# One block for preparation, scan and finish of a hybrid attention and RWKV-7 layer on eight cores

### Which function is being tuned?

```python
# x (1, 1024, 1024), c (1, 1024), all float32
mod = silu(c) @ w_ada + b_ada                     # w_ada (1024, 3072)
shift, scale, gate = split(mod, 3)
h = rms_norm(x, g_pre) * (1 + scale) + shift
q, k, v, g_att, rwkv_in, g_rwkv = split(h @ w_in)
y_att = axial_gqa_attention(q, k, v)              # 8 query heads, 2 key heads, head size 64, softmax over 1024 keys
r, kr, vr, wd, ad = split(centered_shift(rwkv_in, taps))
# RWKV-7, 8 heads, one scan forward and one backward, y summed over both:
#   S = S * w_t - (S kk_t) akk_t^T + v_t k_t^T ;  y_t = S r_t
y_rwkv = group_norm(y) * gn_w + gn_b + bonus
mixed = concat(y_att * silu(g_att), y_rwkv * silu(g_rwkv))
x = x + gate * rms_norm(mixed @ w_out, g_post)
```

### Which lines change?

The barriers in the second half go: `rest` now holds one block, in which each engine runs the preparation with attention, then the ticks, then the end of the finish. Step 6 is prepared in the part with attention, and steps 7 to 11 come two ticks earlier. The finish's loads, its sums for the first three pairs and seven of its eight row groups of w_out are put into ticks. In the projection w_ada's rows are taken in two groups of 256 columns where they were taken in four of 128, and the first two blocks of slot 0 stand ahead of the last rows of part 1. The diff, cut to its core:

```diff
@@ project, TensorE
-                    for j, rows in enumerate(groups):
-                        n = HALF // PARTS
-                        m = pe.matmul(PS[rows, 6, part * n:(part + 1) * n], CB[:, k], WA[part * KD + k][:, j * n:(j + 1) * n],
+                    for j, rows in enumerate(groups[0:2]):
+                        m = pe.matmul(PS[rows, 6, of_part(part)], CB[:, k], WA[part * KD + k][:, j * COLS_OF_PART:(j + 1) * COLS_OF_PART],
                                       start=(k == 0), stop=(k == KD - 1))
...
-                for row in range(KD):
+                for row in range(KD - 2):
                     modulation_rows(1, row)
+                slot(0, [0])
+                modulation_rows(1, KD - 2)
+                slot(0, [1])
+                modulation_rows(1, KD - 1)
                 modulations_turned(1)
-                for part in range(2):
-                    blocks = [(n, k) for n in range(2) for k in range(part * K_OF_PART, (part + 1) * K_OF_PART)]
+                for part, blocks in enumerate((((1, 0), (1, 1)), ((0, 2), (0, 3), (1, 2), (1, 3)))):
@@ rest
-        prepare_and_attend(nc, sem, g, m, keys)
-        release_semaphores()
...
-        scan(nc, sem, g, m, keys, w_out)
-        release_semaphores()
...
-        finish_layer(nc, sem, g, m, gate_sums, x_own, b_gate, g_post, out)
+        R = Prepare(nc, sem, g, m, keys)
+        A = Attention(sem, g, m, R)
+        C = Scan(sem, g, m, R, A)
+        F = Finish(sem, g, m, R, A, C, gate_sums, x_own, w_out, b_gate, g_post, out)
+        with nc.Block() as block:
...
+            def _(pool):
+                A.pads(pool)
+                for p in range(PAIRS):
+                    R.substitute(pool, p, 0, 31)
...
+            def _(dve):
+                A.vector(dve)
+                C.vector(dve, F)
+                F.end_vector(dve)
...
+            def _(pe):
+                A.tensor(pe)
+                C.tensor(pe, F)
+                F.end_tensor(pe)
@@ attention, VectorE, after steps 0 to 5
         R.blocks_turned(dve, 1)
+        R.scaled_keys(dve, last)
         finish(1)
@@ the ticks
-STEPS_AT = {3: 6, 6: 7, 8: 8, 11: 9, 14: 10, 17: 11}
-FIRST_STEP, FIRST_RATES_AT = 6, 0
-CENTRED_AT = {1: 6, 4: 7, 7: 8, 9: 9, 12: 10, 15: 11}
-BY_DECAYS_AT = {2: 6, 5: 7, 10: 9, 13: 10, 16: 11}
-TURNED_AFTER = {7: ((1, 0),), 17: ((2, 0), (2, 1)), 28: ((3, 0),)}
-TURNED_BEFORE = {9: ((1, 1),), 29: ((3, 1),)}
-BLOCKS_TURNED_AT = {9: 2, 18: 3}
+STEPS_AT = {1: 6, 4: 7, 6: 8, 9: 9, 12: 10, 15: 11}
+CENTRED_AT = {2: 7, 5: 8, 7: 9, 10: 10, 13: 11}
+BY_DECAYS_AT = {3: 7, 8: 9, 11: 10, 14: 11}
+TURNED_AFTER = {7: ((1, 0),), 17: ((2, 0), (2, 1))}
+TURNED_BEFORE = {9: ((1, 1),), 30: ((3, 0), (3, 1))}
+BLOCKS_TURNED_AT = {7: 2, 16: 3}
+GATE_TANH_AT, GATE_SUMS_AT, BONUS_AT, POST_SCALE_AT = 17, 20, 22, 42
+ADDED_PAIRS_AT = {24: (0, 1), 34: (2,)}
+MEANS_AT = {26: (0, 1), 36: (2,)}
+CENTRED_PAIRS_AT = {26: (0, 1), 36: (2,)}
+VARIANCES_AT = {28: (0, 1), 38: (2,)}
+NORMED_PAIRS_AT = {28: (0, 1), 38: (2,)}
+ROWS_AT = {25: (0,), 26: (1,), 27: (2,), 29: (3,), 30: (4, 5), 41: (6,)}
@@ the ticks, TensorE
         for t in range(TIMES):
             i = STEPS_AT.get(t)
+            F.tick_tensor(pe, t)
@@ class Finish
+    def project(self, pe, k):
...
+        pe.wait_ge(self.s_wo[k], 16)
+        mixed = self.g["GA"][:, k] if k < PAIRS else self.MR[:, k - PAIRS]
+        for h in range(2):
+            last = pe.matmul(PS[:, h, :], mixed, m["WO"][k][:, h * HALF:(h + 1) * HALF], start=(k == 0), stop=(k == KD - 1))
...
+    def tick_tensor(self, pe, t):
+        if t == GATE_SUMS_AT:
...
+            for h in range(2):
+                last = pe.matmul(PS[:, 2 + h, :], m["ONES"], m["GSUM"][:, h * HALF:(h + 1) * HALF], start=True, stop=True)
...
+        for p in MEANS_AT.get(t, ()):
+            self.means(pe, p)
+        for p in VARIANCES_AT.get(t, ()):
+            self.variances(pe, p)
+        for k in ROWS_AT.get(t, ()):
+            self.project(pe, k)
+
+    def end_tensor(self, pe):
+        self.means(pe, PAIRS - 1)
+        self.variances(pe, PAIRS - 1)
+        self.project(pe, KD - 1)
+
+    def end_vector(self, dve):
+        self.directions(dve, PAIRS - 1)
+        self.centred(dve, PAIRS - 1)
+        self.normed(dve, PAIRS - 1)
...
```

More of the change, by code:

```diff
@@ L688, in modulations_turned @@
                     pe.wait_ge(s_ident, 16)
-                    for j in range(4 * part // PARTS, 4 * (part + 1) // PARTS):
-                        m = pe.transpose(PS[:, 7, j * P:(j + 1) * P], MODS[:, j * P:(j + 1) * P], cst("ident"))
+                    for b in range(K_OF_PART):
+                        columns = MODS[0:HD, of_part(part)][:, b * P:(b + 1) * P]
+                        m = pe.transpose(PS[:, 7, part * P + b * HD:part * P + (b + 1) * HD], columns, cst("ident")[0:HD, 0:HD])
                     m.then_inc(p_mod, 1)
@@ L847, in rest @@
-        finish_layer(nc, sem, g, m, gate_sums, x_own, b_gate, g_post, out)
+        with ExitStack() as attention:
+            m["DGM"] = attention.enter_context(nc.sbuf_tensor("DGM", [P, PAIRS * CH], F32R))
+            m["ONE"] = attention.enter_context(nc.sbuf_tensor("ONE", [P, P], F32R))
+            m["MX"] = attention.enter_context(nc.sbuf_tensor("MX", [P, 2], F32))
+        m["S"], m["SN"] = sb("S", [P, OTHERS, HD]), sb("SN", [P, OTHERS + 1, HD])
+        split.close()
+        m["PLACE"] = st.enter_context(nc.sbuf_tensor("PLACE", [P, 4 * KD * P], F32, side="right"))
@@ new lines, in rest, with _ @@
+        R = Prepare(nc, sem, g, m, keys)
[3 more added lines that the diff above has]
+        with nc.Block() as block:
+            @block.sync
+            def _(sp):
+                for i in range(PAIRS * NSTEP):
+                    R.load(sp, i)
+                F.loads(sp)
+                F.stores(sp)
+            @block.gpsimd
+            def _(pool):
+                A.pads(pool)
+                for p in range(PAIRS):
+                    R.substitute(pool, p, 0, 31)
+            @block.scalar
+            def _(act):
+                A.scalar(act)
+                C.scalar(act, F)
+                F.end_scalar(act)
+            @block.vector
+            def _(dve):
+                A.vector(dve)
+                C.vector(dve, F)
+                F.end_vector(dve)
+            @block.tensor
+            def _(pe):
+                A.tensor(pe)
+                C.tensor(pe, F)
+                F.end_tensor(pe)
@@ L908, in decays_summed @@
     def decays_summed(self, dve, i):
-        m, k = self.m, i - self.first
+        m, k = self.m, i
         TW, FF = m["TW"][:, :], m["FF"][:, :]
@@ L947, in keys_by_rates @@
     def keys_by_rates(self, dve, i):
-        m, u, k = self.m, i % 2, i - self.first
+        m, u, k = self.m, i % 2, i
         KR = m["KR"][:, i % 2]
@@ L1012, in blocks @@
     def blocks(self, act, i):
-        m, p, pos, k = self.m, i // NSTEP, (i % NSTEP) * STEP, i - self.first
+        m, p, pos, k = self.m, i // NSTEP, (i % NSTEP) * STEP, i
         act.wait_ge(self.d_g1, k + 1)
-        if pos == 0 and p > self.first_pair:
-            act.wait_ge(self.d_nt, p - self.first_pair)
+        if pos == 0 and p:
+            act.wait_ge(self.d_nt, p)
         for q in range(4):
@@ new lines, with __init__, pads, finished @@
+class Attention:
+    def __init__(self, sem, g, m, R):
+        self.g, self.m, self.R = g, m, R
+        K0, COLS = g["K0"], PAIRS * CH
+        self.PB = [K0[:, u * COLS:(u + 1) * COLS] for u in range(2)]
+        spare = m["INV"][:, 1].rearrange("p k a b -> p (k a b)")
+        self.NX, self.RD, self.TG = (spare[:, u * COLS:(u + 1) * COLS] for u in range(3))
+        self.g_zero, self.d_one = sem("pads_zeroed"), sem("one_ready")
+        self.p_s, self.d_mx, self.d_dg = sem("scores_ready"), sem("max_ready"), sem("minus_max_ready")
+        self.p_st, self.a_p, self.p_pv = sem("scores_t_ready"), sem("weights_ready"), sem("outputs_summed")
+        self.a_tg, self.d_gate, self.d_rd, self.d_nx, self.d_o = (sem(n) for n in ("attention_gate_tanh", "attention_gate_ready", "inverse_sums", "normalised", "gated"))
+        self.rows_bank = lambda n: 6 if n in (1, 3) else 4
+        self.scores_bank = lambda n: (6, 4)[n % 2]
+    def pads(self, pool):
+        pool.memset(self.m["ND"][:, :, :], 0.0).then_inc(self.g_zero, 1)
+    def finished(self, eng):
+        eng.wait_ge(self.p_pv, KVH * NP)
+    def scalar(self, act):
+        g, m, R, last = self.g, self.m, self.R, 2 * NSTEP
+        PS, VA, GA, cst, KHL, QH, QL = (g[n] for n in ("PS", "VA", "GA", "cst", "KHL", "QH", "QL"))
+        def weight(kv, k):
+            if k == NP:
+                return
+            n = NP * kv + k
+            act.wait_ge(self.p_st, n + 1)
+            if n >= 2:
+                act.wait_ge(self.p_pv, n - 1)
+            act.activation(self.PB[n % 2], PS[:, self.scores_bank(n), :], ACT.Exp, scale=HD ** -0.5).then_inc(self.a_p, 1)
+        R.tanhs(act, 0)
+        R.exps(act, 0)
```

(145 more changed lines are left out.)

1087 lines of the change are left out of this document (474 added, 613 removed).

### What did one profiled run look like?

The page is one execution under the profiler, slowest core; times in us unless marked ns, Lnnn a source line. Parts: engine busy times, 40 slices in busy tenths (PEclk is TensorE's granted clock), DMA queues, the critical chain, the costliest instruction groups (busy, mean ns, idle before and its releaser), DMA issues. The chain is left out here.

```text
span 578.3 us, 10774 instructions; the slowest of 8 cores (572.5 to 578.3 us)
## 1 busy us (share of the span) xinstructions
PE 480.4 (83%) x4426; PEld 389.7 (67%) x4426; DVE 360.9 (62%) x613; ACT 212.2 (37%) x455; POOL 218.4 (38%) x299
## 2 busy tenths in 40 slices
PE   0359999999999999689867956987989899399985
PEld 0227889999999978456544634766877788288742
DVE  3586556573936438577568685796888854244446
ACT  4444483334332124357303612553445312112220
POOL 0030146445552010000289407982399478600000
PEclk9968999999999999899767976997899999889999
DMA  8999313524236275111100001111100000007040
GB/s 229 293 295 292 135 38 101 199 79 150 79 115 191 80 226 183 55 34 49 28 0 0 2 0 56 29 28 29 29 1 2 2 2 3 1 1 281 14 147 36
DMA packets 22818, 50.81 MB, mean 88 GB/s; under 512 B 1904, under 2 KB 13680, under 8 KB 22768
## 3 DMA queue, kind: packets, MB, share of 16 engines
q1 hardware_dynamic: 22768, 50.12, 27.3%
HBM read 44.34 MB, written 5.77 MB: 87 GB/s over the span
## 5 line engine op out<-in xcount | busy, mean ns | idle before, releaser
L720 PE MATMUL PS<-HH,SPLIT 128*128 128x390 f32 x528 | 106.5, 331 | 1.0 <-DVE X L603 1.0
L720 PEld LDWEIGHTS PS<-HH,SPLIT 128*128 128x128 f32 x528 | 87.5, 192 | 4.8 <-issue 4.6
L1143 POOL TENSOR_TENSOR XS<-XS,TMP 128x31 f32<-128x31 f32 (+15 forms) x124 | 74.3, 599 | 9.7
L1141 POOL TENSOR_TENSOR TMP<-NT,XS 128x31 f32<-128x31 f32 (+15 forms) x124 | 69.8, 563 | 9.7
L295 POOL TENSOR_TENSOR SPLIT<-WR,SPLIT 128x1024 fp32r<-128x1024 f32 x11 | 27.1, 2464 | 106.4 <-ACT SPLIT L351 106.4
L720 PE MATMUL PS<-HL,SPLIT 128*128 128x390 f32 (+1 forms) x264 | 57.9, 328 | 0.5 <-DVE HL L575 0.5
L1508 DVE TENSOR_TENSOR PLACE<-PS,RH 128x512 f32<-128x512 f32 (+1 forms) x60 | 37.4, 634 | 28.7 <-PE PS L1580 28.0
L599 DVE SCALAR_TENSOR_TENSOR X<-PS,PRM,X 128x128 f32<-128x128 f32 x72 | 19.4, 344 | 45.7 <-ACT X L388 45.7
L1580 PE MATMUL PS<-PLACE 128*128 128x128 f32 x288 | 45.1, 300 | 3.4 <-DVE PLACE L1508 3.4
L720 PEld LDWEIGHTS PS<-HL,SPLIT 128*128 128x128 f32 x264 | 43.9, 192 | 0.8 <-DVE HL L575 0.8
L610 DVE RECIPROCAL X<-X 128x1024 f32<-128x1024 f32 (+1 forms) x6 | 36.1, 6012 | 12.6 <-ACT X L398 12.6
(11 more groups left out here) (264 smaller groups left out, 997.8 us busy)
## 6 DMA issues: line engine op xcount, KB each, us to landing
WR<-in_w_slots SPq DMA_DIRECT2D x27, 512.0 KB, 4.8
LEFT<-in_w_ada SPq DMA_DIRECT2D x24, 256.0 KB, 9.7
keys<-X SPq DMA_DIRECT2D x8, 576.0 KB, 4.5
KR<-keys SPq DMA_DIRECT2D x12, 384.0 KB, 3.6
X<-in_xt SPq DMA_DIRECT2D x8, 520.0 KB, 10.3
RSTD<-in_w_ada SPq DMA_DIRECT2D x4, 512.0 KB, 4.0
LEFT<-in_w_ada SPq DMA_DIRECT2D x4, 512.0 KB, 4.3
SA<-in_w_out SPq DMA_DIRECT2D x3, 512.0 KB, 6.6
```

The source lines that it names most:

```text
L720: m = pe.matmul(PS[:, slot_banks(n) + b, 0:hi - lo], w[:, n % 2, k, :], h[:, k, lo:hi], start=(k == 0 and term == 0), stop=(k == KD - 1 an ...
L1141: link(pool.tensor_tensor(t, NT[:, j + 1:32, j].unsqueeze(2).broadcast_to((P, low, left)), XS[:, j, 0:left].unsqueeze(1).broadcast_to((P, ...
L1143: step = pool.tensor_tensor(XS[:, j + 1:32, 0:left], XS[:, j + 1:32, 0:left], t, ALU.add)
```

### How fast was the old version?

| | |
|---|---|
| median of 3 runs | 583.48 us |
| the profiled execution's own time | 580.11 us |
| its span, first to last instruction, slowest core | 578.3 us (cores: 572.5 to 578.3) |
| mean granted clock of TensorE, by core | 0.921 to 0.953 |
| busy: PE, DVE, ACT, POOL | 480.4, 360.9, 212.2, 218.4 us |

### What was predicted before the run?

Bounds in turn: TensorE's in-order tick work, GpSimd's substitution of each pair's blocks, the serial finish. 9 + 8 + 12.5 + 2.5 - 12 = 20 us off 583.5, plus a little for the clock: 562 us, range 552 to 572.

### What happened to the run time?

The edit saved 2.9% of the run time.

The changed kernel takes 566.42 us (median of 5 runs) beside 582.11 us for the kernel before on the same chip: ratio 0.9707, 95% interval 0.9662 to 0.9752, so 17 us less. (Medians here leave nothing out, and two of the five runs, at 607 us, lay in a slower state of the chip; the ratios are of undisturbed runs alone.)

What follows compares the result with a forecast made beforehand.

Steps and rivals of the forecast that it cites:

- The handover: Between attention and scan: preparing step 6 beside attention without a barrier removes TensorE's 4.23 us and VectorE's 5.65 us waits; 8 to 10 us.
- Earlier steps free GpSimd: Pairs 1 to 3 start sooner; the 7.67 us before pair 3's memset and VectorE's 8.33 us wait mostly go; 8 us.
- a little: Over the whole kernel: a small extra gain, given no number, from a clock that sinks less after shorter gaps.
- The finish: After y, 12.5 of 17.5 us go; about 17 us of TensorE work moves into ticks, 5 fitting waits, 12 lengthening them.
- The start: In the projection: slot 0's first blocks fill the 2.22 us wait for w_ada and part of the next gap; 2 to 3 us.
- The strongest way to the slow side: VectorE paces ticks 0 to 17, all 17 us moved show, only 12.5 return; about 588 us; slower by over 1%: 0.03.

### Why was the prediction right in its total and where its steps missed?

The main cause, by the runs: the change saves 17 us because the preparation is no longer cut off from the scan and its last steps come earlier. With the barrier between attention and scan put back alone the kernel took 573.7 us (ratio 0.985 where the change has 0.9707), which is 8.3 us of the 17. With the preparation steps back at their old ticks alone it took 570.8 us (0.9806), 5.8 us. With the finish's work taken back out of the ticks alone it took 562.6 us (0.9674, interval 0.9612 to 0.9736): that part saves nothing. Each of these differences is known to about 4 us. All three put back gave 578.3 us (0.9956, interval 0.993 to 0.9983), so together they hold 14.5 of the 17 us, and the parts add up to nearly that: 8.3 + 5.8 + 0 = 14.1.

**The handover, 8 to 10 us: right, at its lower end.** The prediction took TensorE's 4.23 us and VectorE's 5.65 us of waiting at the start of the scan. From the last step beside attention to tick 0 it took 10.6 us before and takes 3.5 with the change, 7.1 us less, and the barrier alone costs 8.3 us. The mechanism is two waits, one behind the other: with the barrier TensorE idled 6.42 us until VectorE's last product, then VectorE 6.95 us until TensorE's first products, at a granted clock of 0.50. Each worked while the other waited, so their sum is not the cost. The ticks behind it did not make it up (110.0 us to tick 20 against 109.2).

**Earlier steps free GpSimd, 8 us: the size near, the path missed.** The prediction said that both the 7.67 us before GpSimd began pair 3 and the 8.33 us for which VectorE waited for pair 3's inverses would mostly go, and took its 8 us from that. The second went: GpSimd ended at 486.2 us and VectorE came at 495.9, so 9.7 us are to spare. The first did not: 6.97 us stayed. It used to end with the turning of pair 3's blocks; those are now turned earlier, and it ends with the turning back of pair 2's inverses, which frees GpSimd's buffer and stands behind them in VectorE's queue. The Trainium skill says on the page "PSUM — Partial Sum Buffer", section "Engine vs sequencer instructions", that the queues of ScalarE, VectorE and GpSimd are strict first in, first out; the trace agrees, with GpSimd ready at 440.1 us and started at 447.1, when VectorE had done a 1.97 us transpose, two additions, a state update and the 3.77 us pair of transposes ahead.

But that wait is not what the old ticks cost. With the steps back at their old ticks GpSimd was still done 6.8 us before VectorE came for pair 3, and 5.1 of the lost us stood at tick 20 already (114.3 us from tick 0, against 109.2). On two of the eight cores of that run the same ticks took 110.4 us at granted clocks of 0.92 and 0.97, on the other six 114.1 to 114.9 at 0.84 and 1.00 or 0.92 and 0.88. So about 4 us of this part are TensorE at its lower clock, the term that the prediction called "a little", and about 1 us is the order of the work: with the old ticks and the clock high the first ten ticks took 3.8 us less than with the change and the next ten 5.0 more. What let the clock fall on six cores and not on two was not taken apart. GpSimd's wait counts only when the finish is out of the ticks: there tick 20 to tick 30 took 41.4 us with the old ticks and 36.9 with the new ones.

**The finish, 12.5 us back, 12 us paid: the net about right, one term missed.** The prediction let some 5 us of the moved TensorE time fit into waits, and that held: against the kernel with this work behind the ticks, some 15 us of row groups and sums made the way from tick 0 to the complete y 10.1 us longer (201.0 against 190.9). Of the other 5, TensorE's wait for pair 3's inverses at tick 30 gave half, 3.39 us without the work and 0.85 with it, and the clock the other half: after the longer wait 9.2 us ran at a granted clock of 0.69, which took 6.6 us at 1.00. On the other side the way from y to the last row group went from 17.5 to 4.6 us, 12.9 us as said, but that group now takes 3.78 us in place of 1.88, so 11.0 came back: TensorE had nearly nothing to do for 5 us before it, and the granted clock was 0.51 from 549 to 554 us, the 1.2 GHz level. The prediction counted only what follows the last projection, 7 us, and that did stay at 7.0. The Trainium skill puts it so on the page "TensorE: Matmul & The Clock Gate", Part 1, "What's actually happening": "the default state is throttled, and activity releases the throttle." The trace agrees: the same four matmuls took 1.88 to 1.98 us in the full ticks. Both ends together explain why the overlap is worth nothing: the finish before was itself full on TensorE (eight row groups and the sums back to back from 553.1 to 571.3 us), so the move carried TensorE time from one full place to another. Beside the kernel with the finish behind the ticks, 10.1 us were paid and 8.6 came back behind y (24.1 against 15.4 us), a net of 1.5 us that the runs cannot tell from nothing. On the old schedule, with TensorE waiting 6.46 us at tick 30, the overlap was worth 0.1%, which is not measurable either.

**The start, 2 to 3 us: wrong.** The prediction let the first blocks of slot 0 fill the wait for w_ada and kept the lead. With the projection as before the ratio was 0.9704 against 0.9707. Over the eight cores the third of four turnings of the modulations came 1.8 us earlier with the change (49.0 against 50.8 us), and the last did not (60.3 against 60.2). What took the 1.8 us between the two was not taken apart.

**The sum.** 20 us were forecast with 562 us, 17 measured with 566.4. Up to the complete y the forecast was 9 + 8 + 2.5 - 12 = 7.5 us of lead, and the traces show 7.1. That is partly luck: start and handover brought 8.2 us where 11.5 were forecast, and the ticks lost 1.1 where 4 were forecast (4.8 gained to tick 20 although the gate sums came in, then 3.1 and 2.8 lost). Behind y 11.0 us came back of 12.5, the last row group's 1.9 us being the difference. The strongest way to the slow side, that VectorE paces ticks 0 to 17 and earlier steps only move its waits, came only in part. Its picture of VectorE holds where the clock stayed high, as just said, with VectorE busy for 54.8 of the 59.3 us before tick 10 in the changed kernel. Its time did not come, since the earlier steps are worth 5.8 us over all, most of it by the clock.

What stays open: which of step 6 beside attention, the second barrier and the early loads and gate sums holds the last 0.4% was not tried apart.

### What carries over to other kernels?

Before work is moved from a serial tail into a loop, look at whether the tail waits or works: here the engine that the work runs on was full in both places, and the move paid nothing, long as the tail was. What a barrier costs is read from each engine's wait up to its first useful input and from whether the loop behind it makes the late start up; here the starting engine waited 6.4 us and nothing was made up. Where a slow helper engine feeds a loop, read what releases each of its starts: once one releaser is moved earlier, the next in its producer's queue takes over. And see whether the loop still waits for the helper at all: with 6.8 us to spare at pair 3, the gain of an earlier schedule was mostly the clock's, not the helper's.

### What did the runs show of the hardware?

The same ticks of the same kernel took 110.4 us on two cores and 114.1 to 114.9 us on the other six of one run, by one more stretch of TensorE at the lower clock: between two of these cores the second ten ticks took 54.9 us at a granted clock of 0.97 and 59.4 us at 0.88. A short quiet stretch at the very end of this kernel was paid for in the stage behind it: TensorE had 1 us of small matmuls in 5 us, and then its granted clock was 0.51 and the last group took 3.78 us where it took 1.88. Three parts undone one by one cost 1.4%, 1.0% and -0.3% of the time before, 2.1% in sum, and 2.5% together, which agrees within the intervals.
